# Gate and GLU projections of a hybrid S5 / delta-rule trunk: plain fp32 matmuls replaced by split fp32r matmuls

### Which function is being tuned?

```python
def mixer(h, s5r0, s5i0, S0, conv0, p, l):
    proj = h @ p['w_in'][l]
    u, qkv, z, a_lg, b_lg, gate_a, gate_b = jnp.split(proj, split_at, axis=-1)
    y_s5, s5r, s5i = s5_ssm(u, ...)
    y_s5 = jax.nn.gelu(y_s5).astype(h.dtype)
    glu_a, glu_b = jnp.split(y_s5 @ p['w_s5_glu'][l], 2, axis=-1)
    branch_a = glu_a * jax.nn.sigmoid(glu_b)
    ...
    o, S = gated_delta_chunked(q, k, v, g, beta, S0.astype(f32))
    o = rmsnorm(o, p['gdn_norm_w'][l]) * jax.nn.silu(z ...)
    branch_b = o.reshape(nb, L, GDN_WIDTH) @ p['w_gdn_out'][l]
    merged = jax.nn.sigmoid(gate_a) * branch_a + jax.nn.sigmoid(gate_b) * branch_b
    out = merged @ p['w_out'][l]
```

### What was edited?

Of the 24 units of a layer the first three stay as they are. For the other 21 ScalarE copies the weight slot into an fp32r high part, GpSimd subtracts it for the low part, and TensorE forms three products per block. Buffers for the parts (three pairs) lie over tensors that are free by then. The activations are split once (`mh`, `ml`; `uh`, `ul`), high part by ScalarE, low part by GpSimd. The scaling of the samples' states goes from GpSimd to VectorE, into the loop of their updates, and the store of one state from GpSimd's queue to ScalarE's.

```diff
@@ -59,6 +59,8 @@
          "skq2": 1, "skq3": 1, "svt": 1, "so": 1, "so1": 1, "on": 1}
 LATE = {"y": 4, "k": 4, "ln": 2, "e": 2, "turn": 2, "x0": 2}
 assert sum(UNITS.values()) == 3 * KD and sum(LATE.values()) == ADA_S
+WHOLE = UNITS["y"]
+SPLIT = sum(UNITS.values()) - WHOLE
 MIX_S = UT + 4 * NH + 2 * KD + 2 * KD * UT // SLOT + KD * NH // SLOT + KD * KD // SLOT
 UP_S, DOWN_S = 2 * FT * KD // SLOT, FT * KD // SLOT
 FFN_S = UP_S + DOWN_S
@@ -131,6 +133,7 @@
         mu = sx[:, 3, :]
         gd = sb("gd", [P, 12, 3 * NH])
         qn = sb("qn", [P, 3 * 2 * NH])
+        uh = sb("uh", [P, UT, N], F32R)
         dg = sb("dg", [NB, 2, NH, NB])
         rowb = sb("rowb", [P, 2, NH * NB])
         ktk = sb("ktk", [P, P])
@@ -154,6 +157,9 @@
         behind = 2 * KD * N + 512
         uT, zs = over("uT", [P, UT, N], where(whi), behind, F32), over("zs", [P, NH, N], where(whi), behind + UT * N, F32)
 
+        ul = over("ul", [P, UT, N], where(whi), behind)
+        mh, ml = over("mh", [P, KD, N], slab_at, NH * (3 + N) + 4), over("ml", [P, KD, N], where(hT), 0)
+
         ident, upper, strict, blk, blkT = (masks[:, i, :] for i in range(5))
 
         def ar(at, *shape):
@@ -179,6 +185,9 @@
         abt = ar(at_r + 2560, JT, 2, 32)
         abk = arena[:, 12 * B1:13 * B1].rearrange("p (u c s) -> p u c s", u=UT, c=2)
         cka = ar(13 * B1, JT, 2, 32)
+        pairs = ((where(bpk), 0, where(ckk), 0), (where(cpk), 0, where(bt), 0), (arena_at, 12 * B1, arena_at, 13 * B1))
+        usplit = [(over(f"uhi{i}", [P, SLOT * P], a, b), over(f"ulo{i}", [P, SLOT * P], c, e))
+                  for i, (a, b, c, e) in enumerate(pairs)]
         sq = ar(3 * B1, KD, N)
         xsq = cv[:, 0:KD, :]
 
@@ -343,6 +352,15 @@
             steps = list(UNITS)
             at = sum(UNITS[s] for s in steps[:steps.index(step)])
             return range(at, at + UNITS[step])
+
+        def unit_at(l, u):
+
+            at, k = (FFN0_END if l else ADA_S) + UT + S5_STEPS + ADA_S * len(ADA_IN[l]), 0
+            for step, n in UNITS.items():
+                k += n
+                if u < k:
+                    return at + u
+                at += LATE.get(step, 0)
 
         def ada_ends(l):
 
@@ -518,15 +536,37 @@
                     if j in Y_AFTER:
                         s5_y(l, Y_AFTER.index(j))
 
+                def split_unit(u, names, xh, xl, kt):
+
+                    assert stream.pos == unit_at(l, u) and stream.blk == 0
+                    i = u - WHOLE
+                    hi, lo = usplit[i % 3]
+                    pe.wait_ge(sem("ulo_done"), SPLIT * l + i + 1)
+                    for half, name in enumerate(names):
+                        ps = open_bank(pe, name)
+                        for k in range(kt):
+                            b = slice((half * kt + k) * P, (half * kt + k + 1) * P)
+                            for n, (w, x) in enumerate(((hi, xh), (lo, xh), (hi, xl))):
+                                ins = pe.matmul(ps[:, 0:N], w[:, b], x[:, k, :], start=k == 0 and n == 0,
+                                                stop=k == kt - 1 and n == 2)
+                                if stream.owed:
+                                    ins.then_inc(used, 1)
+                                    stream.owed = False
+                        close(ins, name)
+                    stream.pos, stream.owed = stream.pos + 1, True
+
                 def unit(u):
-                    if u < 2 * KD:
+                    if u < WHOLE:
                         project(("in", l, UT + S5_STEPS + u), lambda k: hT[:, k, :], KD)
+                    elif u < 2 * KD:
+                        if u == WHOLE:
+                            pe.wait_ge(sem("ml_done"), l + 1)
+                        split_unit(u, [("in", l, UT + S5_STEPS + u)], mh, ml, KD)
                     else:
                         m = u - 2 * KD
                         if m == 0:
-                            pe.wait_ge(sem("gelu_done"), UT * (l + 1))
-                        for half in range(2):
-                            project(("glu", l, 2 * m + half), lambda k: uT[:, k, :], UT)
+                            pe.wait_ge(sem("ul_done"), l + 1)
+                        split_unit(u, [("glu", l, 2 * m + half) for half in range(2)], uh, ul, UT)
 
                 def fill(step):
                     for u in units(step):
@@ -1061,6 +1101,12 @@
                     filled(act, ("adt",) + ADAS[n - 2])
                 act.activation(adas[:, :], bank[7][:, :], ACT.Copy).then_inc(sem("ada_copied"), 1)
 
+            def unit_high(l, u):
+
+                n = unit_at(l, u)
+                act.wait_ge(landed[n % RING], 16 * (n // RING + 1))
+                act.activation(usplit[(u - WHOLE) % 3][0][:, :], ring[:, n % RING, :], ACT.Copy).then_inc(sem("uhi_done"), 1)
+
             def unit(l, u):
 
                 if u < 2 * KD:
@@ -1073,6 +1119,8 @@
                     if m >= 2:
                         act.wait_ge(sem("glu_done"), KD * l + m - 1)
                     gives(act.activation(tmp[:, m % 2, :], ps[:, 0:N], ACT.Sigmoid), name)
+                if WHOLE <= u < WHOLE + SPLIT - 2:
+                    unit_high(l, u + 2)
 
             def mixer(l):
                 def fill(step):
@@ -1128,12 +1176,15 @@
 
                 act.wait_ge(sem("s_back"), JT // 2 * (l + 1))
                 act.activation(sq, cv[:, 0:2 * NH, :], ACT.Square).then_inc(sem("qk_sq"), 1)
+                act.activation(mh[:, :, :], hT[:, :, :], ACT.Copy).then_inc(sem("mh_done"), 1)
                 for i in range(UT):
                     if i == UT - 1:
                         fill("y")
                     act.wait_ge(sem("y_sum"), UT * l + i + 1)
                     act.activation(uT[:, i, :], uT[:, i, :], ACT.Gelu_apprx_tanh).then_inc(sem("gelu_done"), 1)
 
+                for u in (WHOLE, WHOLE + 1):
+                    unit_high(l, u)
                 act.wait_ge(sem("nrm_ss"), l + 1)
                 act.activation(qn[:, :], qn[:, :], ACT.Sqrt).then_inc(sem("nrm_root"), 1)
 
@@ -1147,6 +1198,7 @@
                     act.activation(mats["dec"][c], mats["dec"][c], ACT.Exp).then_inc(sem("a_dec"), 1)
                     ps = filled(act, name)
                     gives(act.activation(mats["qg"][c], ps[:, :].rearrange("p (h t) -> p h t", h=NH), ACT.Exp), name)
+                act.activation(uh[:, :, :], uT[:, :, :], ACT.Copy).then_inc(sem("uh_done"), 1)
                 for step in ("norm", "k", "ln", "e"):
                     fill(step)
                 for s in range(3):
@@ -1190,7 +1242,10 @@
                                          ACT.Copy), name)
 
                 ada_copy(ADAS.index(ADA_LATE[l]) + 1)
-                for step in ("skq0", "skq1", "skq2", "skq3", "svt"):
+                fill("skq0")
+                act.wait_ge(sem("sp_done"), l + 1)
+                act.dma_start(gdnp_out[l], s_pr).then_inc(sem("sp_out"), 16)
+                for step in ("skq1", "skq2", "skq3", "svt"):
                     fill(step)
 
                 act.wait_ge(sem("os_done"), l + 1)
@@ -1209,6 +1264,7 @@
                 act.activation(whi[:, m % SPL, :], ring[:, r, :], ACT.Copy).then_inc(sem("hi_done"), 1)
 
             squares("x_mix")
+            act.wait_ge(sem("sp_out"), 16)
             act.wait_ge(sem("gs_out"), 16)
             for s in range(LAG):
                 n = MIX0_END + s
@@ -1254,6 +1310,7 @@
                     s = k - (KD - LAG)
                     n = MIX1_END + s
                     high(n % RING, 16 * (n // RING + 1), s, FFN_S + s + 1)
+            act.wait_ge(sem("sp_out"), 32)
             act.wait_ge(sem("gs_out"), 32)
             act.dma_start(iota, iota_in).then_inc(ld["iota"], 16)
             root(4)
@@ -1828,7 +1885,9 @@
                 for i in range(NB):
                     if i == NB // 2:
                         fill("so1")
-                    v.wait_ge(sem("s0_dec"), NH * l + i // 2 + 1)
+                    if i % 2 == 0:
+                        part, e = s0[:, 4 * i:4 * i + NB, :], eg[:, 4 * i:4 * i + NB, None]
+                        tt(part, part, bc(e, [P, NB, P]), ALU.mult)
                     name = ("so", l, i)
                     ps = filled(v, name)[:, :].rearrange("p (a b) -> p a b", b=P)
                     gives(v.tensor_tensor(s0[:, 4 * i:4 * i + 4, :], s0[:, 4 * i:4 * i + 4, :], ps, ALU.add), name)
@@ -2238,16 +2297,27 @@
                 pool.dma_start(conv_out[l], cvo[:, :, :, :]).then_inc(sem("cv_out"), 16)
                 pool.wait_ge(sem("s5o_done"), l + 1)
                 pool.dma_start(s5_out[l], s5o[:, :, :, :]).then_inc(sem("s5_out"), 16)
-                pool.wait_ge(sem("sp_done"), l + 1)
-                pool.dma_start(gdnp_out[l], s_pr).then_inc(sem("sp_out"), 16)
-                taken(pool, ("sgb", l))
-                for h in range(NH):
-                    filled(pool, ("skq", l, h // 2))
-                    part, eg = s0[:, NB * h:NB * h + NB, :], rowb[:, 0, NB * h:NB * h + NB, None]
```

(19 more changed lines are left out.)

### What does the profiler show before the change?

The page is one execution under the profiler, slowest core; times in us unless marked ns, Lnnn a source line. Parts: engine busy times, 40 slices in busy tenths (PEclk is TensorE's granted clock), DMA queues, the critical chain, the costliest instruction groups (busy, mean ns, idle before and its releaser), DMA issues.

```text
span 2076.4 us, 30149 instructions
## 1 busy us (share of the span) xinstructions
PE 1985.2 (96%) x11386; PEld 1657.6 (80%) x11386; DVE 1515.1 (73%) x2180; ACT 1067.8 (51%) x1300; POOL 149.2 (7%) x240
## 2 busy tenths in 40 slices
PE   7899999799998899999799999999999999999996
PEld 3678888799997678888688778887888878888784
DVE  6895324555574885224799998999989999898986
ACT  2213210445432222210477776777768777787773
POOL 3440010000004330010000000000000000000000
PEclk9999999899999999999799999999999999999998
DMA  8486334455543455334299999999989999899992
GB/s 344 165 288 213 120 130 152 173 183 182 182 143 102 163 182 179 137 103 167 82 343 369 341 355 325 345 371 341 353 322 352 370 344 349 315 361 373 340 340 95
DMA packets 142618, 523.91 MB, mean 252 GB/s; under 512 B 16144, under 2 KB 16656, under 8 KB 141712
## 3 DMA queue, kind: packets, MB, share of 16 engines
q1 hardware_dynamic: 140112, 508.82, 68.1%
q10 hardware_dynamic: 1728, 7.90, 1.1%
q0 software_dynamic: 640, 5.35, 0.7%
HBM read 515.57 MB, written 6.43 MB: 251 GB/s over the span
## 4 chain that ended last, share of the span: by engine, by line
PE 83%; DVE 10%; ACT 2%; POOL 2%; issue 1%; DMA 1%; ACTq 0%; DVEq 0%
PE bank L905 26%; PE bank L274 17%; PE bank L931 15%; PE bank L771 11%; PE bank L435 4%; DVE wlo L2108 3%; PE bank L451 1%; PE bank L852 1%; DVE arena L1366 1%; ACT whi L1209 1%; PE bank L892 1%; DVE slab L1600 1%; PE bank L730 1%; PE bank L599 1%; PE bank L862 1%
## 5 line engine op out<-in xcount | busy, mean ns | idle before, releaser
L2108 DVE TENSOR_TENSOR wlo<-ring,whi 128x1024 fp32r<-128x1024 f32 x756 | 910.1, 1222 | 165.2 <-ACT whi L1209 159.4
L1209 ACT ACTIVATE whi<-ring 128x1024 fp32r<-128x1024 f32 x756 | 799.3, 1059 | 315.9 <-PE bank L905 150.9
L274 PE MATMUL bank<-hT,ring 128*128 128x264 f32 x1408 | 333.4, 396 | 13.2 <-ACT hT L1055 8.3
L274 PEld LDWEIGHTS bank<-hT,ring 128*128 128x128 f32 x1408 | 271.1, 195 | 67.1 <-issue 15.0
L905 PE MATMUL bank<-whi,gh 128*128 128x512 f32 x896 | 285.8, 400 | 3.1 <-DVE wlo L2108 2.3
L905 PE MATMUL bank<-whi,gl 128*128 128x512 f32 x896 | 279.5, 393 | 0.0
L905 PE MATMUL bank<-wlo,gh 128*128 128x512 f32 x896 | 278.7, 392 | 0.0
L905 PEld LDWEIGHTS bank<-wlo,gh 128*128 128x128 f32 x896 | 168.2, 188 | 39.2
L905 PEld LDWEIGHTS bank<-whi,gl 128*128 128x128 f32 x896 | 168.0, 188 | 37.9
L905 PEld LDWEIGHTS bank<-whi,gh 128*128 128x128 f32 x896 | 161.1, 188 | 36.9 <-DVE wlo L2108 5.6
L931 PE MATMUL bank<-whi,eh 128*128 128x512 f32 x448 | 142.3, 399 | 3.2 <-DVE wlo L2108 3.2
(11 more groups left out here) (382 smaller groups left out, 2377.7 us busy)
## 6 DMA issues: line engine op xcount, KB each, us to landing
ring<-in_w SPq DMA_DIRECT2D x964, 512.0 KB, 5.2
out_gdns<-arena POOLq DMA_DIRECT2D x2, 2048.0 KB, 8.0
arena<-in_gdn ACTq DMA_DIRECT2D x2, 1536.0 KB, 6.9
xT<-in_x ACTq DMA_DIRECT2D x1, 1056.0 KB, 9.0
out_y<-hT SPq DMA_DIRECT2D x1, 1056.0 KB, 3.9
arena<-in_gdn ACTq DMA_DIRECT2D x2, 512.0 KB, 4.2
masks<-in_masks ACTq DMA_DIRECT2D x1, 512.0 KB, 11.1
cpk<-in_cpk SPq DMA_DIRECT2D x1, 512.0 KB, 5.3
```

The lines of the kernel that those rows point to most:

```text
L274: ins = pe.matmul(out, w, rhs, start=start, stop=stop)
L1209: act.activation(whi[:, m % SPL, :], ring[:, r, :], ACT.Copy).then_inc(sem("hi_done"), 1)
L2108: v.tensor_tensor(wlo[:, m % SPL, :], ring[:, (low.base + m) % RING, :], whi[:, m % SPL, :].bitcast(F32), ALU.subtract).then_inc(sem("lo_d ...
```

### What were the times without the change?

| | |
|---|---|
| median of 3 runs | 2083.66 us |
| profiled execution | 2078.24 us, span 2076.4 us |
| TensorE / weight loads busy | 96% / 80% |
| VectorE / ScalarE / GpSimd busy | 73% / 51% / 7% |
| mixer of layer 0, windows 195 to 334 us | TensorE busy 136.6 of 139 us, granted clock 1.00 but 0.83 at 300 to 320 |
| same windows | VectorE busy 54.2 us, ScalarE 24.0 us, GpSimd 8.6 us |
| dense feed-forward, 400 to 550 us | TensorE and weight loads busy throughout, DMA share 0.55 |

### Did it help?

New time over old: 1.0058, so slower.

The changed kernel takes 2093.24 us, the median of 8 runs (2090.28 to 2096.36), against 2081.85 us before (8 runs, 2072.77 to 2086.67). The ratio is 1.0058, 95% interval [1.0044, 1.0072]: slower by some 11 to 12 us. The profiled execution has a span of 2091.6 us against 2076.4, that is 15.2 us more; the profiled execution before, 2078.24 us, was 3.6 us shorter than that median before, and the changed one lay at its median.

The account below looks back on a forecast made before the run. TensorE was taken to set the pace in each mixer's recurrence. Shorter steps (-26 us), last-step waits (+17), slow clock (+6), ScalarE's copy (+2) and first steps (+3) summed to +2 us: 2085 us, range 2073 to 2096.

Parts of the forecast that it names:

- TensorE sets the pace, and a split step takes 2.95 us instead of 3.56: Each mixer's recurrence: TensorE's chain is almost gapless; each changed projection step saves 0.61 us, 26 us over 42 steps.
- The low halves that GpSimd makes, 1.9 us each, hide behind TensorE in most steps: Projection steps: GpSimd makes each low half in 1.9 us, two steps ahead, hidden in most steps but not the last.
- The last step waits for GpSimd, 8.5 us a layer, and the clock is slow behind it, 3 us: Mixer's end: last low half follows VectorE's updates, scalings and the store; 17 us in all, plus 6 for slow clock.
- the clock's term: Behind the wait for the last step: slow TensorE clock adds 3 us a layer, 6 in all.
- 17 + 6: Mixer's end, both layers: 17 us of waiting for the last low half plus 6 us of slow clock.
- the four scalings on VectorE: Mixer's end: state scalings, near 1.22 us each on VectorE, counted into the delay before the last low half.
- ScalarE's added copy ahead of the squares, 2 us in all: Ahead of the squares at 309.70: ScalarE's extra copy adds about 1 us a layer, 2 in all.
- The first steps, behind a busy VectorE, lose perhaps 3 us in all: First projection steps of the mixers: they stand behind a busy VectorE and lose perhaps 3 us in all.
- -26 + 17 + 6 + 2 + 3 = +2 us: Whole kernel: shorter steps, last-step wait, slow clock, ScalarE's copy and first steps, in that order; no clear change.
- the forecast's strongest way to the other side: Low halves and first steps also wait on GpSimd and VectorE, clock stays low longer: 2094 us; chance of slower 0.34.
- The term of the head: Mixer's start: first steps behind a busy VectorE, put at perhaps 3 us in all.

### Why the end of the mixer came as forecast and its head did not

**TensorE sets the pace, and a split step takes 2.95 us instead of 3.56: right for the step, and for the pace in the middle of the mixer.** A split step is one weight slot with its three fp32r products per block. In the changed kernel its 24 matmuls take 2.92 us; over 42 steps that saves 26.9 us. In the middle of the delta rule, where 14 of a layer's steps lie, both layers became 7.4 us shorter, of the 9.0 us that 14 x 0.64 gives.

**The low halves that GpSimd makes, 1.9 us each, hide behind TensorE in most steps: right for TensorE's waits, not for the price.** One takes 2.36 us, and TensorE waited for one only ahead of a layer's last step.

**The last step waits for GpSimd, 8.5 us a layer, and the clock is slow behind it, 3 us: right, with the clock's term too large.** GpSimd's queue had the last low half behind the eight state updates and their store. TensorE waited 7.9 us in each layer, and the step behind it took 4.49 and 5.40 us instead of 2.92, 1.6 and 2.5 us more. With nothing changed but this low half put ahead of the store, the kernel took 2073.99 us against 2093.24: this one order cost 19.3 us, where I had reckoned 17 + 6. I had laid the wait to the four scalings on VectorE as well; with them still on VectorE the wait was gone, so alone they do not make it, and how much of its length was theirs no run parts.

**ScalarE's added copy ahead of the squares, 2 us in all: about right.** It lies on the chain with 1.05 us in each layer, just ahead of the squares.

**"The first steps, behind a busy VectorE, lose perhaps 3 us in all": this step failed.** The stretch from the last state-space output to the first update of the inverse grew by 5.2 us in layer 0 and 9.1 us in layer 1, 14.3 us in all, and the 0.64 us that each of its four split steps saves did not show there either (5.1 us for both layers). In the changed kernel VectorE, not TensorE, sets the end of that stretch: the chain runs over it almost throughout, and TensorE waited for it three times in layer 0, 5.7 us in all. VectorE had little to spare, as before the change it already worked there without a gap from 190.2 to 210.3 us. I had counted GpSimd's subtractions by whether they finish in time, as if VectorE went on beside them. It does not: a VectorE addition of 128x8, some 0.2 us before, stayed busy 9.72 us in layer 0 until GpSimd's run of three subtractions was over, a copy of 128x4 took 2.35 us instead of 0.17 in layer 1, and multiplies by masks that take 0.69 us took up to 2.6. In layer 1 some 2.5 us more came by way of the clock: behind a wait of 3.4 us for VectorE TensorE's granted clock was 0.50 for 5 us, and VectorE then waited 4.9 us for the matmuls of the first update where it waited 2.4 in layer 0. With GpSimd writing zeros instead of subtracting in this stretch, so that the first six split steps and the layer input lacked their low parts, both stretches were back at 43.0 us (42.9 and 43.0 before) and the kernel took 2078.05 us; a write of zeros also takes 0.95 us where a subtraction took 2.36, and that run does not part the two. The savings of the four steps did not show in that run either, so the subtractions alone do not account for those 5.1 us; what else kept them from showing stays open. With the first three subtractions moved to VectorE the kernel took 2089.72 us; the later ones still held VectorE.

The Trainium skill, "SBUF — State Buffer", section "Who interferes with whom", says that a VectorE instruction with two inputs in SBUF contends with a GpSimd instruction that reads SBUF, and that the one that comes second waits in full. The trace agrees: of two equal multiplies of two SBUF operands near 214 us the one that began 0.05 us ahead of GpSimd took 0.69 us and the one behind it 2.00, and a copy out of a PSUM bank between them took its usual 0.69.

**The sum and the forecast.** I summed -26 + 17 + 6 + 2 + 3 = +2 us and forecast no clear change at 2085 us, with 2073 to 2096 as the range; measured were 2093.24 us, slower by 0.58%. The two profiled executions give: -26.9 for the shorter steps; the head's longer stretch and its savings that do not show, 14.3 + 5.1 = 19.4; at the end 15.2 longer and 3.8 us of six shorter steps that do not show, 19.0; in the middle 3.0 of its 17.9 not realized. That is +14.5 of the 15.2 us between them; the medians lie 11.4 us apart. The term of the head was 3 where it measured 19.4; the end was 17 + 6 = 23 where it measured 19.0, and the others stood within about 1 us. The range held because it was wide: the forecast's strongest way to the other side, first steps that also wait on GpSimd and VectorE and a clock that stays low, 2094 us, lies nearer to what happened than its 2085, though it too has waits where VectorE was held.

**The main cause, outright.** The gain of 27 us on TensorE was real and was lost to what the change gave GpSimd: an order in its queue that makes the last step wait (19.3 us by the run with that order alone put right) and subtractions that stop some of VectorE's operations in the one stretch where VectorE sets the pace (15.2 us by the run that writes zeros in their place). Either of the two taken away leaves a kernel that is faster than before, by 0.4% and 0.26%, though the one with zeros lacks low parts of its products; with the order put right and the first three subtractions on VectorE it took 2067.30 us, 0.70% faster than before.

**My own experiment's forecast failed too.** I expected eight such GpSimd subtractions a layer, added to the kernel before with nobody waiting for them, to cost 9 to 16 us; it took 2081.34 us against 2081.49. Two small additions were held for 8 us there as well, but these subtractions were shorter (1.86 us), VectorE had 3.3 us to spare at that place and two later ones met it idle, so the stretches grew by only 2.5 us each. The profiled execution gave 1.5 us of that back behind layer 0, at a better clock; why the median shows none of it stays open. What holding costs depends on what it meets.

### What carries over to other kernels?

Work handed to an idle GpSimd is not free for VectorE: ask which VectorE operations with both operands in SBUF, or copies between SBUF tensors, will run meanwhile, and whether VectorE has slack in that stretch; in this kernel TensorE never waited for such subtractions in the middle of the mixer, where it set the pace, and they cost some 15 us at its head, where VectorE did. When small work for the critical engine is put into another engine's queue, read what stands ahead of it there: one low half behind a store cost 19 us, and moving one line gave it back. A shorter operation on the bounding engine brings its saving only where that engine still sets the end afterwards.

### What did the runs show of the hardware?

- GpSimd's instructions that follow without a gap kept a VectorE addition of two SBUF operands waiting for the whole run, not for one instruction: three in 9.3 us in the changed kernel, four in 7.4 us in the run with subtractions alone; the held addition ended within 0.1 us of the run's end, and so did a held copy of 128x4 in layer 1 of the changed kernel.
- It works the other way as well: GpSimd's subtraction that started 0.05 us behind a VectorE multiply took 2.84 us instead of 2.36.
- A GpSimd instruction that only writes held a copy within SBUF: in the run with zeros, VectorE's copy of 128x32 took 0.70 us instead of 0.18, from 199.97 until just behind the write of 199.68 that lasted 0.95.
- A GpSimd subtraction of 128x1024 of two tensors takes 2.36 us, of one tensor from itself 1.86, and VectorE does it in 1.2.
- TensorE's granted clock over 305 to 345 us was 0.91 before, with a wait of 1.3 us in it, 0.83 changed, with waits of 2.3 and 7.9 us, and 0.91 again with the last low half ahead of the store, without the wait of 7.9; a step of 24 matmuls behind such a wait took 4.49 to 5.58 us instead of 2.92.
